# The first C job of the short convolution inside the last scan chunk, earlier gate weights, and a moved residual

### Which function is being tuned?

```python
hn = rmsnorm(u, norm_w)
z_ssd, xbc, dt_raw, z_sc, b_sc, c_sc, h_sc = jnp.split(hn @ w_in, SPLITS, axis=-1)
...
y, new_state = ssd_chunked(padf(xs), padf(dt), a, padf(bm), padf(cm))       # prompt, chunks of 128
y, new_state = ssd_recurrent(xs, dt, a, bm, cm, ssm_state)                  # sample, one step
y = y.reshape(b, t, D_SSD) * jax.nn.silu(z_ssd.astype(jnp.float32))
y_ssd = rmsnorm(y, ssd_norm_w)
v = c_sc * h_sc
v_full = jnp.concatenate([sc_buf, v], axis=1)
y_sc = b_sc * causal_dwconv(v_full, conv_sc_w)
y_sc = rmsnorm(y_sc * jax.nn.silu(z_sc), sc_norm_w)
out = jnp.concatenate([y_ssd, y_sc], axis=-1) @ w_out
return u + out, new_state, new_ssd_buf, new_sc_buf
```

### What does the change do?

C of tile 0 takes banks 6 and 7 as the Z jobs do, is copied to the gate's buffer `zraw[0]` instead of `raw[0]`, and two of its three blocks run at yields 5 and 4 of chunk 7; the third runs before `fin_pe`. The weights of two Z jobs a chunk are asked for inside the chunk's GpSimd work. The residual of tile 7 goes to `Sf` at the point where the final norm's weights were loaded; these go to the place of tile 7's residual, after all residuals.

```diff
@@ jobs_and_blocks
-        if kind == "C" and i == 0:
+        if kind == "H" and i == 0:
             holder = {}
...
+            if kind == "C" and i == 0:
+                bank = 6 + n % 2
@@ buffers
-        gfbc = Sf
+        gfbc = big[:, 20480:24576].bitcast(F32)
...
-        out_acc += [St[k].rearrange("p j n -> p (j n)") for k in range(2)] + [big[:, 20480:24576].bitcast(F32), smp_f]
+        out_acc += [St[k].rearrange("p j n -> p (j n)") for k in range(2)] + [Sf, smp_f]
@@ Z_PARTS
-... if i < 5 or part in ((0, 1, 2, 4) if i < 7 else (0, 1, 2))})
+... if i < 5 or part in ((0, 1, 2, 4) if i < 7 else (0, 1, 2, 4, 5))})
@@ ssd_pool
                                 in1=sm[:, i, :].unsqueeze(2).to_broadcast([128, 32, 64]), op=ALU.mult).then_inc(*pool_ssd("xdd", i))
+                if i < 7:
+                    w_pool(e, JZ + 4 + 2 * i)
                 e.wait_ge(*act_ssd.at("sb", i - 1))
...
                             in1=chunk(i)[4].unsqueeze(2).to_broadcast([128, 32, 64]), op=ALU.mult).then_inc(*pool_ssd("decay", i))
+            if 0 <= i < 6:
+                w_pool(e, JZ + 5 + 2 * i)
@@ fin_pe
-            e.wait_ge(*act_ev.at(OF_JOB[JS][0] - 1))
+            e.wait_ge(*act_ev.at(OF_JOB[JS][2]))
@@ c_act
-                    e.wait_ge(*dve_z.at(7))
-            e.copy(out=raw[0][:, 3 + c0:3 + c1], in_=bank(bk)[:, 0:c1 - c0]).then_inc(*act_ev(n))
+                    e.wait_ge(*act_z.at("sample", 14))
+            e.copy(out=(raw[0][:, 3 + c0:3 + c1] if f else zraw[0][:, c0:c1]), in_=bank(bk)[:, 0:c1 - c0]).then_inc(*act_ev(n))
@@ h_dve
+            cin = raw[0][:, 3 + c0:3 + c1] if f else zraw[0][:, c0:c1]
+            if f == 0:
+                e.wait_ge(*dve_z.at(7))
@@ out_sp
-            e.wait_ge(*dve_smp.at("dot", 15, 15))
-            e.dma_start(out=gfbc[:], in_=fnormw_bc).then_inc(*d_gf.dma())
-            for ti in (0, 1, 2, 3, 4, 5, 6, 8, 7):
+            for ti in (7, 0, 1, 2, 3, 4, 5, 6, 8):
                 R, usrc, ydst, i = TILES[ti]
-                if ti == 0:
+                if ti == 7:
+                    e.wait_ge(*dve_smp.at("dot", 15, 15))
+                elif ti == 0:
...
-                elif ti == 7:
-                    e.wait_ge(*dve_norm.at("tile", 15))
...
+            e.wait_ge(*dve_norm.at("tile", 15))
+            e.dma_start(out=gfbc, in_=fnormw_bc).then_inc(*d_gf.dma())
@@ tensor_program
+            for _ in gate:
+                pass
             fin_pe(e)
...
-                    proj_pe(e, j, n)
+                    if j > JS:
+                        proj_pe(e, j, n)
@@ scalar_program
                     for _ in range(Z_PARTS.get((i, part), 0)):
-                        z_copy_act(e, next(gate))
+                        if i == 7 and part == 5:
+                            while gated < 16:
+                                z_silu_act(e, gated)
+                                gated += 1
+                        if copied < 48:
+                            z_copy_act(e, next(gate))
+                        else:
+                            c_act(e, JS, next(gate))
...
-            while gated < 16:
-                z_silu_act(e, gated)
-                gated += 1
+            for n in gate:
+                c_act(e, JS, n)
             fin_act(e)
@@ gpsimd_program
             for i in range(-1, 8):
                 ssd_pool(e, i)
-                if 0 <= i < 6:
-                    w_pool(e, JZ + 4 + 2 * i)
-                    w_pool(e, JZ + 5 + 2 * i)
             for j in range(JS, JS + 64):
-                w_pool(e, j)
+                if j > JS:
+                    w_pool(e, j)
```

More of the change, by code:

```diff
@@ L516, in build @@
         Z_PARTS = {(-1, 0): 1}
-        Z_PARTS.update({(i, part): 1 for i in range(8) for part in range(6) if i < 5 or part in ((0, 1, 2, 4) if i < 7 else (0, 1, 2))})
+        Z_PARTS.update({(i, part): 1 for i in range(8) for part in range(6) if i < 5 or part in ((0, 1, 2, 4) if i < 7 else (0, 1, 2, 4, 5))})
         def z_steps_pe(e):
             e.wait_ge(*act_smp.at("spread", 1))
-            for n in range(OF_JOB[JZ][0], OF_JOB[JS][0]):
+            for n in range(OF_JOB[JZ][0], OF_JOB[JS][2] + 1):
                 for _ in proj_steps_pe(e, n):
@@ L1214, in h_dve @@
                 e.wait_ge(*act_gate.at("sv", j - 4))
-            e.tensor_tensor(out=raw[1][:, 3 + c0:3 + c1], in0=bank(bk)[:, 0:c1 - c0], in1=raw[0][:, 3 + c0:3 + c1], op=ALU.mult).then_inc(*dve_ev(n))
+            e.tensor_tensor(out=raw[1][:, 3 + c0:3 + c1], in0=bank(bk)[:, 0:c1 - c0], in1=cin, op=ALU.mult).then_inc(*dve_ev(n))
         def h_act(e, j, n):
@@ L1683, in scalar_program @@
                     e.activation(out=dtS[:, 1, :], in_=dtS[:, 1, :], func=AF.Exp).then_inc(*act_smp("da"))
-            gate = iter(range(OF_JOB[JZ][0], OF_JOB[JS][0]))
+            gate = iter(range(OF_JOB[JZ][0], OF_JOB[JS][2] + 1))
             copied, gated = 0, 0
@@ L1701, in scalar_program @@
                     for _ in range(Z_PARTS.get((i, part), 0)):
-                        z_copy_act(e, next(gate))
+                        if i == 7 and part == 5:
[6 more added lines that the diff above has]
+                            c_act(e, JS, next(gate))
                         copied += 1
                     if part == (4 if i < 0 else 5):
-                        while gated < copied // 3:
+                        while gated < min(16, copied // 3):
                             z_silu_act(e, gated)
                             gated += 1
-            while gated < 16:
-                z_silu_act(e, gated)
-                gated += 1
+            for n in gate:
+                c_act(e, JS, n)
             fin_act(e)
@@ L1717, in scalar_program @@
                     if kind == "C":
-                        c_act(e, j, n)
+                        if f:
+                            c_act(e, j, n)
                     elif kind == "H":
```

### What does the profiler show before the change?

One profiled execution on the slowest core, in us unless ns is written; L12 is line 12 of the kernel. 1 busy time (PEld: TensorE's weight loads), 2 busy tenths in 40 slices (PEclk: granted clock), 3 DMA queues, 4 the chain that ended last, 5 costly groups with the idle time before them and its releaser, 6 DMA issues.

```text
span 1350.6 us, 24657 instructions; the slowest of 8 cores (1335.5 to 1350.6 us)
## 1 busy us (share of the span) xinstructions
PE 1268.1 (94%) x8596; PEld 758.8 (56%) x8596; DVE 847.0 (63%) x1782; ACT 603.3 (45%) x1118; POOL 243.4 (18%) x247
## 2 busy tenths in 40 slices
PE   4899999999999999889989899999999999999996
PEld 2455556766666556555656456666655654444443
DVE  4478886566557667676588987665857338231226
ACT  5488774476535576662454233433333220000312
POOL 0100000000005354542651111211111100000030
PEclk9899999999989999898999899999998999999999
DMA  8976545334022231317468589999997729533345
GB/s 229 189 153 131 129 100 105 64 65 77 17 48 33 38 58 33 63 34 186 73 137 166 132 191 186 212 171 202 200 189 170 141 66 262 115 63 63 63 101 215
DMA packets 75200, 164.37 MB, mean 122 GB/s; under 512 B 4141, under 2 KB 42197, under 8 KB 70245
## 3 DMA queue, kind: packets, MB, share of 16 engines
q0 software_dynamic: 20816, 82.39, 36.9%
q1 hardware_dynamic: 53450, 80.01, 20.1%
q10 hardware_dynamic: 812, 0.38, 0.1%
HBM read 218.36 MB, written 27.32 MB: 182 GB/s over the span
## 4 chain that ended last, share of the span: by engine, by line
PE 73%; DMA 11%; DVE 9%; issue 5%; ACT 2%; POOL 0%; DVEq 0%; SPq 0%; ACTq 0%; POOLq 0%
PE ps L508 52%; PE ps L1429 13%; DMA ssm_smp<-s_post 3%; DMA s_big<-xs 3%; DMA s_Wp<-w_cols 2%; DVE s_post L1072 2%; DMA s_Sf<-scr 2%; DVE s_post L1146 1%; PE ps L756 1%; DVE s_junk L1075 1%; DVE s_big L1240 1%; DMA s_gi<-xs 1%; PE ps L348 1%; PE ps L633 1%; DVE s_gi L1192 1%
## 5 line engine op out<-in xcount | busy, mean ns | idle before, releaser
L508 PE MATMUL ps<-s_big,s_Wp 128*128 128x347 bf16 (+2 forms) x4992 | 763.9, 314 | 29.7 <-DVE s_tsb L1259 8.3
L508 PEld LDWEIGHTS ps<-s_big,s_Wp 128*128 128x128 bf16 x4992 | 487.8, 98 | 297.9 <-issue 36.3
L576 DVE SCALAR_TENSOR_TENSOR s_big<-s_big,s_cvec 128x1040 f32<-128x1040 f32 (+1 forms) x132 | 174.4, 1321 | 39.8 <-ACT s_big L550 30.1
L486 POOL DMA_DIRECT2D s_Wp<-w_cols x124 | 66.9, 541 | 689.1 <-PE ps L508 645.4
L508 PE MATMUL ps<-s_post,s_Wp 128*128 128x512 bf16 x640 | 144.2, 384 | 3.3 <-ACT s_gi L307 2.6
L1072 DVE SCALAR_TENSOR_TENSOR s_post<-s_Sf,s_smp_f,s_post 128x128 f32<-128x128 f32 x256 | 97.1, 379 | 52.6 <-DMA s_Sf<-scr 33.0
L1429 PE MATMUL ps<-s_Wp,s_post 128*128 128x512 bf16 x512 | 112.3, 379 | 3.3 <-DVE s_big L1476 2.3
L1429 PE MATMUL ps<-s_Wp,s_gi 128*128 128x512 bf16 x512 | 111.9, 379 | 0.0
L1075 DVE SCALAR_TENSOR_TENSOR s_junk<-s_post,s_Sf 128x128 f32<-128x128 f32 x256 | 90.7, 354 | 28.5
L508 PEld LDWEIGHTS ps<-s_post,s_Wp 128*128 128x128 bf16 x640 | 62.4, 99 | 76.6 <-issue 7.3
L1061 ACT ACTIVATE s_post<-s_post,s_smp_f 128x128 f32<-128x128 f32 x256 | 86.8, 392 | 16.1 <-DMA s_post<-sssm 11.4
(11 more groups left out here) (267 smaller groups left out, 1294.7 us busy)
## 6 DMA issues: line engine op xcount, KB each, us to landing
s_Wp<-w_cols POOLq DMA_DIRECT2D x124, 512.0 KB, 7.0
ssm_smp<-s_post SPq DMA_DIRECT2D x16, 1024.0 KB, 9.1
s_Wp<-w_out POOLq DMA_DIRECT2D x7, 2048.0 KB, 15.2
s_gi<-xs SPq DMA_DIRECT2D x12, 1024.0 KB, 9.5
s_Sf<-scr SPq DMA_DIRECT2D x16, 512.0 KB, 13.1
s_big<-xs SPq DMA_DIRECT2D x6, 1024.0 KB, 23.2
y_own<-s_big SPq DMA_DIRECT2D x5, 1024.0 KB, 4.0
s_Sf<-xs SPq DMA_DIRECT2D x2, 1024.0 KB, 12.0
```

The costliest lines, as they stand in the source:

```text
L486: e.dma_start(out=Wp[:, 2048 * s:2048 * (s + 1)], in_=w_cols[col_tile(col)]).then_inc(*d_w[s].dma(j))
L508: ins = e.matmul(bank(bk)[:, 0:c1 - c0], lhsT=Wslot[s][:, kt, :], rhs=src[:, kt, c0:c1], start=(kt == 0), stop=(kt == 15))
L576: e.scalar_tensor_tensor(out=acc[rb][:, lo:hi], in0=raw[rb][:, i + lo:i + hi], scalar=cw(i, ct), in1=acc[rb][:, lo:hi], op0=ALU.mult, op1= ...
```

### How long did it take before?

| what | before |
|---|---|
| time, median of 3 runs | 1358.23 us (1351.97 to 1361.86) |
| the profiled execution | 1352.14 us |
| span of its slowest core (core 5) | 1350.6 us |
| spans of the 8 cores | 1335.5 to 1350.6 us |
| mean granted TensorE clock of the cores | 0.975 to 0.982 |
| busy: TensorE, VectorE, ScalarE, GpSimd | 1268.1, 847.0, 603.3, 243.4 us |

### What was predicted before the run?

TensorE was taken to set the pace in the scan chunks and the projection behind them, 94% busy over the span. Gains of 6.5, 3.6 and 2.3 us sum to 12.4 us, giving 1346 us, range 1338 to 1355.

### Faster or slower?

Faster: a run takes 0.76% less time than it did.

| what | before | after |
|---|---|---|
| median | 1356.83 us (8 runs) | 1346.65 us (8 runs) |
| after : before | | 0.9924, 95% interval 0.9896 to 0.9951 |
| profiled execution | 1352.14 us | 1348.52 us |
| spans of the 8 cores | 1335.5 to 1350.6 us | 1322.3 to 1347.0 us |

The kernel became faster by 0.76%, some 10.3 us; the interval reaches from 6.6 to 14.1 us. Both profiled executions are single runs, and their two slowest cores differ by 3.6 us only. So the two traces are compared by stretches of the program, each given as the median over the eight cores.

The account below looks back on a forecast made before the run.

Parts of the forecast that it names:

- The three terms of 6.5, 3.6 and 2.3 us: Gains counted for earlier gate weight requests in the scan, C blocks in idle time, and tile 7's residual loaded earlier.
- The weights: Scan, 375 to 630 us: earlier requests end TensorE's 7.7 us of waits for weight columns; 6.5 us gained.
- Other engines have slack there: In the scan chunks the other engines have room, so 6.5 us count, 1.2 us kept for waits on VectorE.
- The C job: Scan's end: C blocks fill idle time; transposes begin near 616.5 instead of 613.0 us, 7.1 us work gone; gain 3.6 us.
- The residual: Output stage: tile 7's residual, loaded earlier into the freed state buffer, costs nothing; TensorE's 2.3 us wait is gained.
- The transfers: Sample states' transfers, filling the DMA engines from about 800 to 1016 us, start earlier with the rest.
- its danger: Final state's store and first sample loads start about 3.5 us later, new VectorE waits replace weight waits; ends at 1362 us.

### Why was the prediction right, and where its terms were off?

**The main cause.** The kernel takes 1346.65 instead of 1356.83 us mainly because the first C job moved into the last scan chunk, which is about half of the gain. With that move alone the kernel took 1351.51 against 1357.13 us (ratio 0.9965, interval 0.9935 to 0.9995), and the stretch from the scan's last state add to the first H product of the short convolution fell from 14.7 to 9.6 us. Asking for the gate's weights earlier shortened the scan by about 7 us and gave 2 back; exchanging the residual's place shortened the output projection by 2.9 us. Each of these two alone changed the time by less than it could resolve (ratios 0.9984 and 0.9990, both intervals past 1), so their shares rest on the traces' stretches.

**How near the sum came, and by what luck.** The forecast was 1346 us, 12.4 us below the time of 1358.23 us that stood before it; 10.3 us came. The three terms of 6.5, 3.6 and 2.3 us measured 4.9, 5.1 and 2.9 us, 12.9 in all: one too large and two too small, which nearly cancelled. Chunk 6, 1.0 us longer with more cores at half speed for 6.8 us in it, and the input projection behind the scan, 1.9 us longer, were counted at nothing; with them the stretches give 10.0 us.

**The weights: the direction was right, the term too large.** The prediction said that TensorE's 7.7 us of waits for weight columns would vanish, that the other engines had slack in the scan, and that 6.5 us would remain, 1.2 us being kept for new waits on VectorE. The waits did vanish: 6.9 us were gained up to the start of chunk 5. "Other engines have slack there" is the step that failed. Without its wait TensorE reaches the next chunk 1.3 us earlier against GpSimd, whose xdd product, weight request and state decay follow one another, and the request of 0.6 us now stands ahead of the decay. So the decay runs from 4.1 to 7.7 us after the chunk's start instead of 2.2 to 5.8 us (chunks 2 to 5). VectorE's first decay-masking product, which starts 5.6 to 5.8 us after the chunk's start in both kernels, now falls into it and takes 3.08 instead of 1.2 to 1.3 us. In chunks 1 to 4 gate blocks on TensorE cover most of that. Chunk 5 has only four of them instead of six; TensorE's idle time in it rose from 3.2 to 4.9 us, and it became 2.0 us longer. With the change as it is but the decay cut to a quarter of its columns, the product went back to 1.23 us and chunk 5 from 25.1 to 22.4 us, of which 1.8 us show also on the cores whose clock was the same in it. Net 4.9 us, where 6.5 were counted.

The Trainium skill, on the page "SBUF — State Buffer", section "SBUF: two separate sides", describes one pair of ports that VectorE and GpSimd share as a lock held for a whole instruction, taken by a VectorE operation with two SBUF inputs when GpSimd reads SBUF. This trace agrees: both inputs of the product lie in SBUF, and it ended 1.1 us after the decay did, which is about its whole length when it runs alone.

**The C job: right, and too small.** The prediction counted 3.6 us for the C work that moves out from behind the transposes. The blocks landed as it said: one ahead of the last two head groups, which delayed nothing (chunk 7 up to the last state add takes 19.3 us in both kernels), two behind the state matmuls. What it left out was TensorE's clock. Before, TensorE had idle times of 0.4 to 1.3 us between short work at the scan's end, and its granted clock fell to 1.2 GHz for 10.2 us, over the last part of the chunk and the transposes, which took 3.85 us. With the gaps filled it stayed at 2.4 GHz, and the transposes took 2.18 us together. Less a new wait of 0.4 us between them, that is most of the other 1.5 us of the 5.1 us. The clock goes with the C job and not with the weight waits: the stretch at half speed was there on all eight cores when the weights alone were asked for earlier, and on none when the C job alone was moved. Which of the three blocks keeps it up is not shown.

**The residual: right, and a little small.** The prediction said that VectorE's wait of 10.8 us for tile 7, and with it TensorE's 2.3 us, would go. They went: the output projection fell from 235.5 to 233.0 us against the core on which the waits were read, and from 235.9 to 233.0 us on the median core. With that exchange alone it was also 233.0 us. The cores before differed: two had no such wait of TensorE and took 233.0 us, and three had a half-speed stretch of 3.4 to 6.8 us behind it and took 237.3 to 239.1 us. Loading the final norm's weights last cost nothing that shows: behind the output projection 9.8 to 11.3 us remained before and 9.8 to 10.8 us after.

**The transfers: passed on, not absorbed.** The prediction expected the sample states' transfers to start earlier together with the rest, and named as its danger that they would keep the gain and that new VectorE waits would replace those for weights. Of the second, the 2.0 us in chunk 5 came. From the first H product to the end of the input projection the median core took 473.1 us before and 473.7 to 475.7 us in five kernels, the changed one, three with one part of the change each and the one with the short decay, whose scans ended at different times. The cores of one run differ there by 13 to 23 us. So the gain of the scan is passed on; whether the 1 to 2 us on top are more than this spread stays open.

### What carries over to other kernels?

Where a wait of the busiest engine is taken away, look at which operations of the other engines it had kept apart: here GpSimd's decay slid under a VectorE product and took back 2 of 7 us. Filling idle time right before a dense stretch can be worth more than the work moved, if the granted clock is low there; read the clock of that stretch, not of the span. And where transfers make the cores differ by 20 us, compare stretches by the median core, since the slowest core of one run hides a gain of 10 us.

### What did the hardware show that was not expected?

- A VectorE product of 128 x 1024 bf16 with a normal 1.2 us took 3.08 us on all cores and in five chunks running when a GpSimd product of 3.63 us was under way at its start. Its end came 1.1 us after the other one's each time, which fits being held back until then rather than being slowed.
- TensorE's half-speed stretch at the scan's end had the same length, 10.2 us, on all eight cores of three kernels, and three blocks of some 2.4 us set into the idle times around it removed it on all eight cores of three others. From the chunk's start to that stretch no idle time of TensorE was longer than 1.3 us.
